# Norms of the two layers: plain transposes and a spread row of norm factors in place of products with diagonals

## The diff under test

Where TensorE multiplied x by diagonals, it now turns x by plain transposes, which need x alone, and spreads the norm factors as a row over all partitions with a product of ones and the diagonals. ScalarE copies that row to SBUF and rounds the normed values to the high part; VectorE multiplies turned x by weight and row in one operation and subtracts the high part in a second one. In the second norm TensorE waits for `normed_low` of each pair of chunks.

```diff
-LAY_V, LAY_A = 132, 162
-LAY_DVE, LAY_ACT = 370, 96
+LAY_V, LAY_A = 132, 164
+LAY_DVE, LAY_ACT = 354, 96
...
-        norm_diag = room(24, NT, P)
+        norm_diag, rstd_rows, hT_whole = room(24, NT, P), room(25, T), room(8, KC, T)
...
-                def normed_to_T(ring):
-                    for k in range(0, KC, 2):
-                        bank = ring.open()
-                        for j in range(2):
-                            for t in range(NT):
-                                mm = pe.matmul(bank[:, (2 * j + t) * P:(2 * j + t + 1) * P], x[:, t, (k + j) * P:(k + j + 1) * P],
-                                               norm_diag[:, t, :], start=True, stop=True)
-                        ring.close(mm)
+                def normed_to_T(nth):
+                    pe.wait_ge(S("x_ready"), 3 * l + 1 + 2 * nth)
+                    rows_to_T(pe, V, x)
+                    pe.wait_ge(S("diagonals_ready"), 2 * l + 1 + nth)
+                    bank = A.open()
+                    for t in range(NT):
+                        mm = pe.matmul(bank[:, t * P:(t + 1) * P], ones, norm_diag[:, t, :], start=True, stop=True)
+                    A.close(mm)
...
-                pe.wait_ge(S("diagonals_ready"), 2 * l + 1)
-                normed_to_T(V)
+                normed_to_T(0)
...
-                pe.wait_ge(S("diagonals_ready"), 2 * l + 2)
-                first = V.n
-                normed_to_T(V)
+                normed_to_T(1)
...
-                    V.copied(first + k // 2)
+                    pe.wait_ge(S("normed_low"), 8 * l + 4 + k // 2 + 1)
...
+                def normed_high(nth):
+                    A.give(e.activation(rstd_rows, A.take()[:, 0:T], ACT.Copy), wait=True)
+                    e.sem_inc(S("normed_high"), 1)
+                    for i in range(KC // 2):
+                        e.wait_ge(S("normed_whole"), 8 * l + 4 * nth + i + 1)
+                        e.activation(hT[0][:, 2 * i:2 * i + 2, :], hT_whole[:, 2 * i:2 * i + 2, :], ACT.Copy).then_inc(S("normed_high"), 1)
+
+                normed_high(0)
                 e.wait_ge(S("layer_vectors_in"), 128 * l + 128)
                 high_part(w_few_high, w_few[:])
...
+                normed_high(1)
+
                 def feed_forward_high(n):
...
-                def norm_gains(first):
-                    gains(e, step, hT, V.take, V.give, lambda k: vecl[:, first + k:first + k + 1])
+                def norm_gains(first, nth):
+                    def whole(i):
+                        b = V.take()
+                        for j in range(2):
+                            k = 2 * i + j
+                            ins = stt(hT_whole[:, k, :], b[:, j * T:(j + 1) * T], vecl[:, first + k:first + k + 1], rstd_rows,
+                                      ALU.mult, ALU.mult)
+                            if j == 0:
+                                step.go(ins)
+                        V.give(ins, wait=True)
+                        step.sync()
+                        e.sem_inc(S("normed_whole"), 1)
+
+                    def low(i):
+                        cells = slice(2 * i, 2 * i + 2)
+                        e.wait_ge(S("normed_high"), 10 * l + 5 * nth + i + 2)
+                        tt(hT[1][:, cells], hT_whole[:, cells], hT[0][:, cells].bitcast(F32), ALU.subtract).then_inc(S("normed_low"), 1)
+
+                    e.wait_ge(S("normed_high"), 10 * l + 5 * nth + 1)
+                    whole(0)
+                    for i in range(1, KC // 2):
+                        whole(i)
+                        low(i - 1)
+                    low(KC // 2 - 1)
+                    e.wait_ge(S("normed_low"), 8 * l + 4 * nth + 4)
                     signal("hT_ready")
...
-                norm_gains(0)
+                norm_gains(0, 0)
...
-                norm_gains(16)
+                norm_gains(16, 1)
```

## The program it belongs to

```python
def rmsnorm(x, g):
    xf = x.astype(jnp.float32)
    y = xf * lax.rsqrt(jnp.mean(xf * xf, axis=-1, keepdims=True) + NORM_EPS)
    return (y * g.astype(jnp.float32)).astype(x.dtype)

    for l in range(DEPTH_2):                       # 2 layers
        h = rmsnorm(x, norm_mix[l])                # first norm, nth = 0
        (dq, dk, dv, dz, db, da, ...) = jnp.split(h @ w_in[l], split_pts, axis=-1)
        ...
        x = x + merged @ w_out[l]
        h = rmsnorm(x, norm_ffn[l])                # second norm, nth = 1
        gt, up = jnp.split(h @ w_ffn_in[l], 2, axis=-1)
        x = x + (jax.nn.silu(gt) * up) @ w_ffn_out[l]
```

## The kernel as it stood

| | |
|---|---|
| runs | 2837.52, 2844.61, 2846.0 us, median 2844.61 us |
| profiled execution | 2846.07 us, span 2844.3 us |
| granted TensorE clock, mean | 0.979 |
| TensorE matmul busy | 2685.4 us, 94% of the span |
| VectorE busy | 1921.4 us, 68% |
| ScalarE busy | 1543.6 us, 54% |
| GpSimd busy | 180.8 us, 6% |
| products with the diagonals, line 2320 | 128 records, median 276 ns |

### Its profile

How to read it: one execution, slowest core, us unless ns; L and a number is a source line. 1 busy time by engine, 2 the same in 40 slices (tenths; PEclk the granted TensorE clock), 3 DMA queues, 4 the chain that set the end, 5 groups by cost and what they waited for, 6 DMA issues and landing times.

```text
span 2844.3 us, 42630 instructions
## 1 busy us (share of the span) xinstructions
PE 2685.4 (94%) x15459; PEld 2262.1 (80%) x15459; DVE 1921.4 (68%) x2167; ACT 1543.6 (54%) x1580; POOL 180.8 (6%) x209
## 2 busy tenths in 40 slices
PE   5999998999999999989999999999999999999997
PEld 3666887777777777768897987799897979877996
DVE  3444667999999999975686465645456874656554
ACT  3333546878888787854555443444335564534342
POOL 0000010000000000000082000000000820000000
PEclk9999998999999999999999999999999999999999
DMA  7344538999999999954343015444543430154444
GB/s 272 131 166 183 194 118 337 392 385 385 388 379 389 385 390 380 392 224 173 124 162 136 1 67 205 180 178 159 190 154 143 149 142 7 68 192 186 158 174 185
DMA packets 80079, 613.23 MB, mean 216 GB/s; under 512 B 16053, under 2 KB 21749, under 8 KB 24889
## 3 DMA queue, kind: packets, MB, share of 16 engines
q1 hardware_dynamic: 79928, 611.18, 56.2%
HBM read 610.10 MB, written 1.05 MB: 215 GB/s over the span
## 4 chain that ended last, share of the span: by engine, by line
issue 46%; PE 34%; DVE 8%; POOL 5%; ACT 4%; DMA 2%; POOLq 0%; DVEq 0%; ACTq 0%; SPq 0%
PE psum_scalar L1771 5%; PE psum_scalar L1772 5%; DVE weight_slabs_rounded L1730 3%; PE psum_vector L548 3%; PE psum_vector L550 2%; PE psum_vector L549 2%; POOL arena L3393 2%; PE psum_scalar L575 2%; ACT arena_rounded L1719 2%; PE psum_scalar L548 2%; PE psum_vector L1744 2%; PE psum_scalar L549 2%; PE psum_scalar L550 2%; POOL arena L3396 2%; DMA weight_slabs<-in_mixer_slabs 1%
## 5 line engine op out<-in xcount | busy, mean ns | idle before, releaser
L2143 DVE TENSOR_TENSOR weight_slabs_rounded<-weight_slabs,arena_rounded 128x2048 fp32r<-128x2048 f32 x208 | 477.8, 2307 | 366.8 <-ACT arena_rounded L2140 306.9
L2140 ACT ACTIVATE arena_rounded<-weight_slabs 128x2048 fp32r<-128x2048 f32 x208 | 396.1, 1913 | 395.4 <-PE psum_vector L550 236.7
L548 PE MATMUL psum_scalar<-arena_rounded,arena_rounded 128*128 128x256 f32 (+1 forms) x1456 | 474.7, 326 | 29.0 <-DVE weight_slabs_rounded L2143 15.2
L548 PE MATMUL psum_vector<-arena_rounded,arena_rounded 128*128 128x512 f32 (+3 forms) x1264 | 458.8, 363 | 20.2 <-DVE weight_slabs_rounded L2143 20.1
L1730 DVE TENSOR_TENSOR weight_slabs_rounded<-weight_slabs,arena_rounded 128x2048 fp32r<-128x2048 f32 x195 | 437.8, 2287 | 19.1 <-ACT arena_rounded L1719 11.2
L1719 ACT ACTIVATE arena_rounded<-weight_slabs 128x2048 fp32r<-128x2048 f32 x195 | 367.9, 1910 | 52.7 <-PE psum_scalar L1772 23.1
L550 PE MATMUL psum_vector<-arena_rounded,arena_rounded 128*128 128x512 f32 (+1 forms) x896 | 349.9, 391 | 0.0
L549 PE MATMUL psum_vector<-weight_slabs_rounded,arena_rounded 128*128 128x512 f32 x880 | 345.5, 393 | 0.0
L548 PEld LDWEIGHTS psum_scalar<-arena_rounded,arena_rounded 128*128 128x128 f32 x1456 | 280.7, 193 | 62.2 <-issue 24.7
L1771 PE MATMUL psum_scalar<-arena_rounded,arena_rounded 128*128 128x512 f32 x768 | 310.3, 404 | 19.8 <-DVE weight_slabs_rounded L1730 12.0
L548 PEld LDWEIGHTS psum_vector<-arena_rounded,arena_rounded 128*128 128x128 f32 (+2 forms) x1264 | 238.7, 189 | 62.4 <-DVE weight_slabs_rounded L2143 26.5
(11 more groups left out here) (487 smaller groups left out, 4414.8 us busy)
## 6 DMA issues: line engine op xcount, KB each, us to landing
weight_slabs<-in_layer_slabs SPq DMA_DIRECT2D x103, 2048.0 KB, 7.8
weight_slabs<-in_expert_slabs SPq DMA_DIRECT2D x195, 1024.0 KB, 8.0
arena<-in_expert_slabs SPq DMA_DIRECT2D x96, 1024.0 KB, 7.8
weight_slabs<-in_mixer_slabs SPq DMA_DIRECT2D x32, 2048.0 KB, 7.8
weight_slabs<-in_layer_slabs SPq DMA_DIRECT2D x6, 1024.0 KB, 5.5
arena<-in_mem SPq DMA_DIRECT2D x3, 1024.0 KB, 11.8
arena<-in_b_gate SPq DMA_DIRECT2D x6, 512.0 KB, 8.4
constants<-in_constants SPq DMA_DIRECT2D x1, 1043.5 KB, 9.5
```

Of the source, the lines that this page charges most:

```text
L548: pe.matmul(out, left[0], right[0], start=start, stop=False)
L2140: e.activation(fr(high), low, ACT.Copy).then_inc(S("weights_high"), 1)
L2143: e.tensor_tensor(fr(low), low, fr(high).bitcast(F32), ALU.subtract).then_inc(S("weights_split"), 1)
```

## Forecast, written ahead of the run

Around the norms TensorE was taken to set the pace, except where it waits for VectorE. Two layers, each 2.5 us lost and 1 us gained, made 3 us slower: 2847 us, range 2840 to 2854.

## Measured

The edit hardly moved the run time (+0.23%).

The changed kernel takes 2849.54 us in the median of 15 runs (2847.24 to 2853.72), the kernel before 2843.2 us in as many runs beside it (2837.52 to 2846.0): ratio 1.0023, 95% interval 1.0016 to 1.003. It is 6.3 us slower. The profiled execution took 2851.22 us, its span is 2849.4 us, TensorE's matmul busy time 2677.1 us (2685.4 before), VectorE's 1918.4 us (1921.4), ScalarE's 1554.3 us (1543.6). So the change took 8 us of busy time off TensorE, and yet the kernel became longer: TensorE waits more.

A forecast was written before the change was run, and what follows sets the result against it.

The forecast's parts named there:

- the 3 us of the sum: Both norms over two layers: 2 x (2.5 - 1) = 3 us slower, about 0.1%.
- both terms of the sum: Per layer: narrow product at the first norm about 2.5 us late; second norm gains 1 us.
- The chain at the first norm: First norm: ScalarE's later weight rounding, then VectorE's subtractions and narrow low part, start the narrow product about 2.5 us late per layer.
- A gain of 1 us per layer at the second norm: Second norm: feed-forward products start about 2.3 us earlier, low clock returns 0 to 2.9 us; 1 us gain taken.
- The way to the other side: Both norms: first norm's wait hidden, full TensorE savings of 2 x (1.2 + 2.3) = 7 us, 2836 us; chance of faster 0.1.

## Looking back

### Why the prediction was right in its direction, and what it had wrong

The forecast was 2847 us, 2840 to 2854, most likely no change; measured were 2849.54 us and a ratio of 1.0023. The time lies in the range, and the loss of 6.3 us is double the 3 us of the sum. That the time lies in the range is in part luck: both terms of the sum came out worse than forecast. By the traces they are 4.6 us at each first norm and a loss of 1.5 us at one of the second norms, 10.7 us together, which on 2843.2 us reaches the upper end of the range; some 5.5 us of it came back at a place that the prediction did not look at.

The main cause is the order of work on ScalarE and VectorE at each layer's first norm. ScalarE's copies for the norm now stand ahead of its rounding of the narrow weights and of two weight halves, VectorE, as before the change, subtracts those halves ahead of the narrow weights' low part, and TensorE waits 4.5 us, in both layers, for that low part, a wait that the kernel before did not have. With the narrow weights moved ahead of the norm on both engines, and no work changed, the wait was gone and the kernel took 2839.23 us against 2842.58 us of the kernel before, a ratio of 0.9989 where the change alone has 1.0023: 9.7 us.

**The chain at the first norm: right, but its cost too small.** The prediction built it from the durations of single rows (narrow weights rounded, two halves rounded, two subtractions, narrow low part) and had the narrow product 2.5 us late, after 1.2 us saved on TensorE. In the trace TensorE saved 1.4 us and the narrow product came 3.2 us late, measured from the copy of the layer's vectors at VectorE (1281.03 to 1295.34 before, 1283.07 to 1300.62 after). The prediction called this chain already the path before the change; the trace of before shows no wait of TensorE there, the low part being ready 0.2 us ahead of the narrow product's start, so it was only nearly the path. The rest of the term was missed: behind the wait the clock is low, and the narrow product took 1.4 us more (its result was copied 3.1 us after its start before, 4.4 us after). So the traces give 4.6 us per layer, and not 2.5.

**Later waits gave part of it back: not foreseen.** With the first norm alone changed the kernel took 2846.23 us, 3.7 us more than the kernel before by the medians (4.5 us by the ratio, interval 1.0007 to 1.0025), and not 2 x 4.6. The traces show the largest return where VectorE waits for a bias row of the gates from DMA and TensorE for the weights behind it: that wait was 1.79 and 2.14 us in the two layers, and is 0.70 and 0.83 us now; in the first layer TensorE's granted clock in the 4 us behind it was 0.58 before (1776 to 1780 us) and is 1.00 now (1780 to 1784 us). Together that is 2.6 us in the first layer and 2.9 us in the second, by the distance between the two traces ahead of the wait and behind it (4.63 and 2.00 us; 7.93 and 5.02 us). The rows of the first layer, of the kernel before and of the changed one:

```profile
1775.34 0.50 PE L548 MATMUL psum_vector<-arena_rounded,arena_rounded 128*128 128x512 f32 x1 [1.79 <-DVE weight_slabs_rounded L2143]
```

```profile
1778.88 0.50 PE L548 MATMUL psum_vector<-arena_rounded,arena_rounded 128*128 128x512 f32 x1 [0.70 <-DVE weight_slabs_rounded L2143]
```

Twice 4.6 us less these 5.5 us is 3.7 us, an estimate from single traces that agrees with the timed runs. The shorter wait is there in both layers of all four kernels with the new first norm (0.70 to 1.03 us), also in the one with the narrow weights moved ahead, so its gain over the kernel before is not that of the norm alone. A second return, 1.5 and 1.4 us, depends on the execution: in the trace of before the clock falls behind a wait of 2.6 us for ScalarE (granted 0.63 from 1407 to 1411 us and from 2192 to 2196 us), in the changed kernel's it stays at 1.00 behind the same wait, and with the first norm put back it falls in the first layer (0.65) and not in the second (1.00). With it a single pair of traces lets the whole delay of the first norm vanish by the second norm; the timed runs do not. A trace is one execution, and that of before, at 2846.07 us, was the slower end of runs from 2837.52 to 2846.0 us.

**A gain of 1 us per layer at the second norm: not there.** The prediction had the feed-forward start 2.3 us earlier and up to 2.9 us of that lost to the low clock, and took the middle. The products started 2.1 us earlier in the second layer and 0.8 us in the first, since the diagonals' products there ran partly at the full clock before (5.32 us for 32 records where the second layer took 6.67 us). The low clock took back 2.1 us in the second layer and 2.3 us in the first: 22 and 24 records 0.21 us apart instead of 0.12 us. By the traces that leaves no gain in the second layer and a loss of 1.5 us in the first. With the second norm alone changed the kernel took 2844.58 us, 2 us above the kernel before (ratio 1.0007, interval 0.9998 to 1.0016): the 2 us of gain that the sum has, a ratio of 0.9993, are excluded, and whether it is a loss is not. With 28 records of unused products on TensorE in each layer's wait the changed kernel took 2843.74 us and came to a ratio of 1.0002. The trace of before showed the low clock at the diagonals, behind 3.81 us of idle time; it moved with the idle stretch to the feed-forward's products. The Trainium skill says in "TensorE: Matmul & The Clock Gate", section "What's actually happening", that the throttled state is the default, and activity releases it. The traces agree: granted 0.50 behind the wait, 1.00 when products filled it.

**The way to the other side (the wait hidden and both savings kept, 2836 us): not taken by this kernel, but near.** With the narrow weights moved ahead the first norm's wait was gone, and the kernel took 2839.23 us, with the second norm's low clock still in it.

The two norms' shares, each measured alone, are 3.7 and 2.0 us; their sum, 5.7 us, agrees with the 6.3 us of the whole within the intervals.

### What to carry to other kernels

When work moves to an engine that serves TensorE in program order, look for what stands behind it in that queue: here copies of 0.4 to 0.6 us, with the waits between them, held up a rounding that had been finished long ahead, and the price was TensorE's wait of 4.5 us per layer. Operations that need nothing from the new chain belong ahead of it, and the one that the next product waits for ahead of those that it does not. Here the low clock moved along with the wait, from the diagonals to the feed-forward's products, and cost the 2.1 us that the earlier start had won; so a gain in start time has to be counted to the point where the clock is back.

### What the runs showed of the hardware

The bias row's load, behind the largest return above, landed later in the traces in which an instruction fetch came earlier in it. In the two kernels with the first norm by diagonals the third load of a layer took 9.3 and 9.7 us, and 9.5 and 9.7 us, to land; in the four with the new first norm 8.2 to 8.5 us. The trace's packets show one packet of 16,384 bytes on the instruction queue near it in each case: 4.8 to 5.5 us after the issue of the load in the former, 7.4 to 7.8 us after it in the latter, taking 0.94 to 1.03 us on its DMA engine. The DMA view (packets by queue, MB, share of 16 engines; loads with KB and us to landing) of the kernel before, from the issue at 1763.5 to 1770.1 us, and of the changed kernel, from the issue at 1768.2 to 1775.6 us:

```profile
q1 hardware_dynamic: 176, 2.24, 93.0%
q8 instruction: 1, 0.02, 0.9%
...
arena<-in_b_gate SPq DMA_DIRECT2D x1, 512.0 KB, 9.3
```

```profile
q1 hardware_dynamic: 266, 2.58, 91.9%
...
arena<-in_b_gate SPq DMA_DIRECT2D x1, 512.0 KB, 8.2
```

In the first the fetch (q8) is among the packets of the first 6.6 us; in the second, of 7.4 us, there is none yet. So the change at the norm went with a fetch at another time, and with another wait far from the change. "Runtime: NRT & Kernel Launch" of the Trainium skill, section "Instruction fetch mechanics", says that the sequencer refills its instructions in blocks of 16 KiB through a DMA queue of its own, at a cost that is mostly hidden. The size agrees; if the fetch is the cause, about 1 us of the cost shows here. That it is the cause is argued from six traces with two layers each; no run moved the fetch alone.

A wait can differ and cost nothing. At the end of the first layer's feed-forward TensorE waits 0.53 us for VectorE's low part of a weight half before the change and 2.15 us after it, but the first products of that half and of the half ahead of it, both waiting for VectorE, start 7.88 us apart in both traces (1973.68 and 1981.56, 1977.14 and 1985.02): VectorE sets the pace there. Before, the low clock stretched some products ahead of the wait (0.43 us apart instead of 0.23 us) and so only shortened it. In the changed kernel the low clock fell behind the wait (granted 0.57 from 1986 to 1990 us), and the next 24 records took 7.2 us instead of 5.6 us. With the first norm put back, and with the narrow weights moved ahead, the wait of 2.15 us is the same, the clock behind it stays at 1.00 and the records take 5.6 us, so these 1.6 us belong to that one execution.
